# Final feed-forward layer: the down projection as seven block products for eight, in four streams

**Profiler page.** One profiled execution on the slowest core, in us unless ns is written; L12 is line 12 of the kernel. 1 busy time (PEld: TensorE's weight loads), 2 busy tenths in 40 slices (PEclk: granted clock), 3 DMA queues, 4 the chain that ended last, 5 costly groups with the idle time before them and its releaser, 6 DMA issues. The chain is left out here.

```text
span 3426.3 us, 57684 instructions
## 1 busy us (share of the span) xinstructions
PE 3315.7 (97%) x18405; PEld 2921.8 (85%) x18405; DVE 2151.2 (63%) x4448; ACT 1736.1 (51%) x4099; POOL 1399.6 (41%) x1778
## 2 busy tenths in 40 slices
PE   8999999999999999999999989999999889999999
PEld 7899788999999987788998878888787778888787
DVE  7567673555777777547887575656347775655335
ACT  3678226668777772325665453333335643433333
POOL 6465544555666765213333434443002234443000
PEclk9999999999999999999999999999999899999999
DMA  8211773111212116300000322222465122222464
GB/s 304 69 31 48 275 261 105 38 42 56 63 55 68 57 63 236 137 1 25 0 0 18 112 80 74 91 75 85 145 207 169 50 74 86 80 86 86 136 202 159
DMA packets 111989, 338.31 MB, mean 99 GB/s; under 512 B 11793, under 2 KB 40385, under 8 KB 102978
## 3 DMA queue, kind: packets, MB, share of 16 engines
q1 hardware_dynamic: 111810, 336.12, 28.4%
HBM read 274.18 MB, written 61.10 MB: 98 GB/s over the span
## 5 line engine op out<-in xcount | busy, mean ns | idle before, releaser
L2133 PE MATMUL ps<-down_high,hidden_high 128*128 128x512 f32 x688 | 268.9, 391 | 7.3 <-DVE hidden_low L2000 4.4
L2134 PE MATMUL ps<-down_low,hidden_high 128*128 128x512 f32 x688 | 267.8, 389 | 0.0
L2135 PE MATMUL ps<-down_high,hidden_low 128*128 128x512 f32 x688 | 267.7, 389 | 0.0
L1998 DVE TENSOR_TENSOR down_low<-down_raw,down_high 128x1024 fp32r<-128x1024 f32 x86 | 108.4, 1261 | 248.2 <-ACT down_high L1911 248.0
L2069 PE MATMUL ps<-columns_combined,up_high_even 128*128 128x512 f32 (+1 forms) x648 | 247.1, 381 | 12.2 <-DVE columns_combined L4174 2.8
L2070 PE MATMUL ps<-columns_combined,up_high_even 128*128 128x512 f32 (+1 forms) x648 | 246.0, 380 | 0.0
L2071 PE MATMUL ps<-columns_combined,up_low_even 128*128 128x512 f32 (+1 forms) x648 | 245.9, 380 | 0.0
L2069 PE MATMUL ps<-columns_combined,up_high_odd 128*128 128x512 f32 x616 | 240.5, 390 | 5.5 <-DVE gates L2006 5.5
L2070 PE MATMUL ps<-columns_combined,up_high_odd 128*128 128x512 f32 x616 | 240.4, 390 | 0.0
L2071 PE MATMUL ps<-columns_combined,up_low_odd 128*128 128x512 f32 x616 | 240.2, 390 | 0.0
L1911 ACT ACTIVATE down_high<-down_raw 128x1024 fp32r<-128x1024 f32 x86 | 91.1, 1060 | 284.5 <-PE ps L2135 271.8
(11 more groups left out here) (460 smaller groups left out, 10096.0 us busy)
## 6 DMA issues: line engine op xcount, KB each, us to landing
mod_weights<-in_w_mod SPq DMA_DIRECT2D x48, 1024.0 KB, 6.3
up_raw<-in_w_up SPq DMA_DIRECT2D x44, 1024.0 KB, 4.9
down_raw<-in_w_down SPq DMA_DIRECT2D x88, 512.0 KB, 3.7
hidden_columns<-hidden SPq DMA_DIRECT2D x44, 512.0 KB, 2.6
hidden_columns<-hidden_columns SPq DMA_DIRECT2D x88, 256.0 KB, 3.9
w_unit_raw<-in_w_in_b SPq DMA_DIRECT2D x22, 768.0 KB, 4.5
x_kept<-x SPq DMA_DIRECT2D x24, 512.0 KB, 2.9
group_rows<-unit_rows SPq DMA_DIRECT2D x64, 132.0 KB, 1.8
```

Source lines behind the costliest of these rows:

```text
L2133: nc.tensor.matmul(out, h_hi[to][:, t], down_hi[to][:, cols], start=begin, stop=False)
L2134: nc.tensor.matmul(out, h_hi[to][:, t], down_lo[to][:, cols], start=False, stop=False)
L2135: last = nc.tensor.matmul(out, h_lo[to][:, t], down_hi[to][:, cols], start=False, stop=(end and to == self.slot(h, f, s)))
```

**Timings so far.**

| what | value |
|---|---|
| median of 3 runs | 3432.5 us (3432.32 to 3433.84) |
| the profiled execution's own time, and its span | 3428.09 us, 3426.3 us |
| busy share PE, VectorE, ScalarE, GpSimd | 97%, 63%, 51%, 41% |
| matmuls of the whole program | 18405 |
| mean HBM traffic | 98 GB/s |
| matmuls of a down stage | 24, in 44 stages of this layer |

**Task.**

```python
def conv_ffn(h, w_up, conv_w, conv_b, w_down):
    u = h @ w_up
    gate, val = u[..., :D_FF], u[..., D_FF:]
    gp = jnp.pad(gate, ((0, 0), (1, 1), (0, 0)))
    gate = gp[:, :-2] * conv_w[0] + gp[:, 1:-1] * conv_w[1] + gp[:, 2:] * conv_w[2] + conv_b
    return (jax.nn.silu(gate) * val) @ w_down
...
        h = modulate(rmsnorm_2(x, g_pre_ffn[i]), shift_f, scale_f)
        x = x + gate_f * rmsnorm_2(conv_ffn(h, w_up[i], conv_w[i], conv_b[i], w_down[i]), g_post_ffn[i])
```

**Modification.** The down projection of the last layer alone becomes one level of Strassen-Winograd. Two hidden tiles (even and odd) are taken together, so that tokens, hidden rows and output columns each fall into two halves, and a pair needs seven block products in place of eight. They run in four passes over the 11 pairs (two, two, one and two products), 44 stages again: 24 matmuls each in three passes, 12 in the third. The sums of hidden blocks are made in the up projection and stored with the tiles, once a pair. The sums of weights are made in place in the raw halves by VectorE, two stages ahead; one of them is stored to DRAM for the third pass. Raw halves have four slots. Between the passes partial results are moved or added into the eight rows of `y`, and the last additions are made by `Final`.

```diff
+class SevenDown(FeedForward):
...
+    HALF = FT // 2
+    SLOTS = 4
+    PASSES = ((0, 1), (0, 1), (1,), (0, 1))
...
+        self.s_rows = two("hidden_sums", [P, 3, 512], F32, (172,))[0]
+        self.raw_w = two("seven_weights", [P, 4, 512], F32, (112, 158, 56, 72))
+        self.raw_h = two("seven_hidden", [P, 2, 512], F32, (120, 168, 64, 80))
+        self.w_hi = two("seven_weights_high", [P, 2, 512], F32R, (126, 140))
+        self.w_lo = two("seven_weights_low", [P, 2, 512], F32R, (130, 144))
+        self.hid_hi = two("seven_hidden_high", [P, 2, 512], F32R, (134, 148))
+        self.hid_lo = two("seven_hidden_low", [P, 2, 512], F32R, (154, 178))
...
+    def load(self, sp, n):
+        core, (p, i), s = self.core, self.place(n), n % self.SLOTS
+        done, W, H = self.downs[s], self.raw_w[s], self.raw_h[s]
+        even, odd = self.w_down[2 * i].rearrange("p (c n) -> p c n", c=2), self.w_down[2 * i + 1].rearrange("p (c n) -> p c n", c=2)
+        first, later = slice(0, 512), slice(512, 1024)
+        if p == 0:
+            sp.dma_start(W[:, 0:2], even).then_inc(done.sem, 16)
+            sp.dma_start(W[:, 2:4], odd).then_inc(done.sem, 16)
+            sp.dma_start(H[:, 0], self.hidden_dram[2 * i][:, later]).then_inc(done.sem, 16)
+            sp.dma_start(H[:, 1], self.sums_dram[2 * i][:, 1]).then_inc(done.sem, 16)
+        elif p == 1:
+            sp.dma_start(W[:, 0], even[:, 1]).then_inc(done.sem, 16)
+            sp.dma_start(W[:, 1], odd[:, 1]).then_inc(done.sem, 16)
+            sp.dma_start(W[:, 2], even[:, 0]).then_inc(done.sem, 16)
+            sp.dma_start(H[:, 0], self.sums_dram[2 * i][:, 0]).then_inc(done.sem, 16)
+            sp.dma_start(H[:, 1], self.hidden_dram[2 * i][:, first]).then_inc(done.sem, 16)
+        elif p == 2:
+            sp.dma_start(W[:, 1], self.difference_dram[i]).then_inc(done.sem, 16)
+            sp.dma_start(H[:, 1], self.hidden_dram[2 * i + 1][:, first]).then_inc(done.sem, 16)
+        else:
+            sp.dma_start(W[:, 0], odd[:, 1]).then_inc(done.sem, 16)
+            sp.dma_start(W[:, 1], odd[:, 0]).then_inc(done.sem, 16)
+            sp.dma_start(H[:, 0], self.sums_dram[2 * i][:, 2]).then_inc(done.sem, 16)
+            sp.dma_start(H[:, 1], self.hidden_dram[2 * i + 1][:, later]).then_inc(done.sem, 16)
...
+    def keep_difference(self, sp, n):
+        core = self.core
+        sp.wait_ge(core.weight_sums.sem, core.weight_sums.at(self.sums_made(n + 1)))
+        sp.dma_start(self.difference_dram[n], self.raw_w[n % self.SLOTS][:, 2]).then_inc(self.difference_stored(n).sem, 16)
...
+    def early(self, n):
+        p, i = self.place(n)
+        return i if p == 2 and i < 8 else 8 + i if p == 3 else None
...
+        def store(f, f_even):
+            sp.wait_ge(core.hidden_sums.sem, core.hidden_sums.at(2 * f))
+            sp.dma_start(self.hidden_dram[f_even], cv[:, 0]).then_inc(core.stored0.sem, 16)
+            sp.dma_start(self.hidden_dram[f_even + 1], cv[:, 1]).then_inc(core.stored1.sem, 16)
+            sp.dma_start(self.sums_dram[f_even], self.s_rows[:]).then_inc(core.sums_stored.sem, 16)
...
+            if s == 0 and (not isinstance(f, int) or f > 0):
+                store(f, f - 2)
+        self.walk(sp, step)
+        sp.wait_ge(core.up_lo.sem, core.up_lo.at(3 * FT))
+        sp.wait_ge(core.products.sem, core.products.at(7 * (FT - 1)))
+        sp.wait_ge(core.stored0.sem, core.stored0.at(8 * FT - 16))
+        sp.wait_ge(core.stored1.sem, core.stored1.at(8 * FT - 16))
+        sp.wait_ge(core.sums_stored.sem, core.sums_stored.at(8 * FT - 16))
+        self.load(sp, 0)
+        self.load(sp, 1)
+        store(FT, FT - 2)
+        sp.wait_ge(core.products.sem, core.products.at(7 * FT))
+        self.load(sp, 2)
+        self.load(sp, 3)
+        for n, p, i in self.stages():
+            if n >= self.SLOTS:
+                sp.wait_ge(core.down_lo.sem, core.down_lo.at(2 * (n - self.SLOTS) + 2))
+                if n - self.SLOTS < self.HALF:
+                    kept = self.difference_stored(n)
+                    sp.wait_ge(kept.sem, kept.at(16 * (n // self.SLOTS)))
+                if n == self.HALF - 1:
+                    sp.wait_ge(core.stored0.sem, core.stored0.at(8 * FT))
+                    sp.wait_ge(core.stored1.sem, core.stored1.at(8 * FT))
+                    sp.wait_ge(core.sums_stored.sem, core.sums_stored.at(8 * FT))
+                self.load(sp, n)
+            if 0 <= n - 2 < self.HALF:
+                self.keep_difference(sp, n - 2)
+            if self.early(n) is not None:
+                core.enter(self.tail.mark)
+                self.tail.sync_early(sp, self.early(n))
+                core.enter(self.mark)
...
+    def high_of(self, act, n):
+        core, s, r, parts = self.core, n % 2, n % self.SLOTS, self.parts_of(n)
+        if n == 1:
+            act.wait_ge(core.products.sem, core.products.at(7 * FT))
+        if n >= 2:
+            self.multiplied(act, n - 2)
+        self.loaded(act, n)
+        act.activation(self.hid_hi[s][:, parts], self.raw_h[r][:, parts], ACT.Copy).then_inc(core.down_hi.sem, 1)
+        if n < 2 * self.HALF:
+            act.wait_ge(core.weight_sums.sem, core.weight_sums.at(self.sums_made(n + 1)))
+        act.activation(self.w_hi[s][:, parts], self.raw_w[r][:, parts], ACT.Copy).then_inc(core.down_hi.sem, 1)
...
+    def pair_sums(self, dve, f):
+
+        core, cv = self.core, self.cv
+        a21, a11, a22, a12 = cv[:, 0, 0:512], cv[:, 0, 512:1024], cv[:, 1, 0:512], cv[:, 1, 512:1024]
+        s1, s2, s4 = (self.s_rows[:, n] for n in range(3))
+        s3, at = a21, 2 * f - 2
+        dve.wait_ge(core.hidden.sem, core.hidden.at(f + 1))
+        need(dve, core.sums_stored, 8 * (f - 1))
+        dve.tensor_tensor(s1, a21, a22, ALU.add).then_inc(core.hidden_sums.sem, 1)
+        dve.wait_ge(core.hidden_sums.sem, core.hidden_sums.at(at + 1))
+        dve.tensor_tensor(s3, a11, a21, ALU.subtract).then_inc(core.hidden_sums.sem, 1)
+        dve.tensor_tensor(s2, s1, a11, ALU.subtract).then_inc(core.hidden_sums.sem, 1)
+        dve.wait_ge(core.hidden_sums.sem, core.hidden_sums.at(at + 3))
+        dve.tensor_tensor(s4, a12, s2, ALU.subtract).then_inc(core.hidden_sums.sem, 1)
...
+    def sums_of_weights(self, dve, n):
+        core, W, at = self.core, self.raw_w[n % self.SLOTS], self.sums_made(n)
+        self.loaded(dve, n)
+        if self.place(n)[0] == 0:
+            b11, b12, b21, b22 = (W[:, c] for c in range(4))
+            t1 = t2 = b12
+            t4 = b21
+            dve.tensor_tensor(t1, b12, b11, ALU.subtract).then_inc(core.weight_sums.sem, 1)
+            dve.wait_ge(core.weight_sums.sem, core.weight_sums.at(at + 1))
+            dve.tensor_tensor(t2, b22, t1, ALU.subtract).then_inc(core.weight_sums.sem, 1)
+            dve.wait_ge(core.weight_sums.sem, core.weight_sums.at(at + 2))
+            dve.tensor_tensor(t4, b21, t2, ALU.subtract).then_inc(core.weight_sums.sem, 1)
+        else:
+            b12, b22, b11 = (W[:, c] for c in range(3))
+            t1, t3 = b12, b22
+            dve.tensor_tensor(t3, b22, b12, ALU.subtract).then_inc(core.weight_sums.sem, 1)
+            dve.wait_ge(core.weight_sums.sem, core.weight_sums.at(at + 1))
+            dve.tensor_tensor(t1, b12, b11, ALU.subtract).then_inc(core.weight_sums.sem, 1)
+
+    def low_of(self, dve, n):
+        core, s, r, parts = self.core, n % 2, n % self.SLOTS, self.parts_of(n)
+        dve.wait_ge(core.down_hi.sem, core.down_hi.at(2 * n + 1))
+        dve.tensor_tensor(self.hid_lo[s][:, parts], self.raw_h[r][:, parts], self.hid_hi[s][:, parts].bitcast(F32), ALU.subtract)\
+           .then_inc(core.down_lo.sem, 1)
+        dve.wait_ge(core.down_hi.sem, core.down_hi.at(2 * n + 2))
+        dve.tensor_tensor(self.w_lo[s][:, parts], self.raw_w[r][:, parts], self.w_hi[s][:, parts].bitcast(F32), ALU.subtract)\
+           .then_inc(core.down_lo.sem, 1)
+
+    def first_down_low(self, dve):
+        self.sums_of_weights(dve, 0)
+        self.low_of(dve, 0)
+        self.sums_of_weights(dve, 1)
+
+    def down_vector(self, dve):
+        core, y, ps, used = self.core, self.y, self.core.ps, self.core.acc_used_dve
+
+        def fold(out, a, b, after):
+            dve.wait_ge(core.acc.sem, core.acc.at(after))
+            dve.tensor_tensor(out, a, b, ALU.add).then_inc(used.sem, 1)
+        for n, p, i in self.stages():
+            if n + 1 < 4 * self.HALF:
+                self.low_of(dve, n + 1)
+            if n + 2 < 2 * self.HALF:
+                self.sums_of_weights(dve, n + 2)
+            if p < 3 and self.last(n):
+                for t in range(4):
+                    first, later = y[:, t], y[:, 4 + t]
+                    x_bank, y_bank = ps[:, t, :], ps[:, 4 + t, :]
+                    if p == 0:
+                        dve.wait_ge(core.acc_used_act.sem, core.acc_used_act.at(t + 1))
+                        fold(later[:, 512:1024], later[:, 0:512], y_bank, 5 + t)
+                    elif p == 1:
```

(138 more changed lines are left out.)

98 lines of the change are left out of this document (added).

**Effect.** New time over old: 1.0144, so slower.

The changed kernel takes 3482.59 us in the median (3476.4 to 3493.31), beside 3433.17 us for the kernel before: a ratio of 1.0144, 95% interval 1.0132 to 1.0156. It is slower by 49 us, far above the forecast of 3429.5 us and outside its range.

What follows compares the result with a forecast made beforehand. The prediction took TensorE to bound the down projection: -29.8 us for 132 fewer matmuls, +16 start, +2 first pass, +3 folds and loads, +7 tail, about -2, rounded to -3, giving 3429.5 us, range 3417 to 3442.

Steps and rivals of the forecast that it cites:

- four things that give back the gain: Down projection: late start 16 us, first pass 2, folds and loads around the third pass 3, longer tail 7, against 29.8 gained.
- the last pair's: Start of the down projection: four pair sums behind the last hidden tile, about 0.65 us each, counted in the late start.
- forecast -9 us: Down projection without the tail: 29.8 us gained by 132 fewer matmuls, less losses of 16, 2 and 3 us.
- 16 were forecast: Start of the down projection: sums, stores and queued loads make the third stage begin near 3206, not 3190.4: 16 us lost.
- The folds behind the second pass and the third pass's loads: Around the third pass: eight VectorE folds before the next low part cost 2 us, loads beside the old rows 1 us.
- The 2 us of the first pass: First pass of the down projection: 1.83 MB per 5.4 us stage, 340 GB/s, about the queue's limit, costs 2 us.
- the stronger form: First pass: the queue sustains only 281 GB/s, so a stage takes 6.5 us, some 10 us in all; kernel near 3441 us.
- the 330 assumed: Start of the down projection: the queue moves the pair's store and the third stage's loads at some 330 GB/s.
- The end, forecast at 7 us: Last four token tiles: fold, multiply and finish take about 3.1 us each, products come 0.7 us apart; tail grows 7 us.
- The forecast of -3 us: Whole kernel: the gain and all losses sum to about -2 us, rounded to -3 as the landing may be earlier.
- The strongest way to the slower side: First pass of the down projection: queue at no more than 281 GB/s, kernel near 3441 us; slower by any way 0.25.

**Why the prediction was wrong.**

**The main cause.** The change puts four sums over the hidden pair into the up projection, on VectorE. Two of them meet GpSimd's low parts of the next weights, whose instructions they have to wait out: a pass of 0.69 us took 3.99 us and the next 2.77 us, and the four ended after 8.1 us. VectorE's next passes came behind them, and the pair's stores went out only then, 8.9 us behind the addition to the gates that VectorE makes just ahead of the sums; ScalarE, which needs the buffer of the even tile, began its pass 11.7 us behind that addition where it was 8.0. With that the next gates came late. TensorE waited for such gates 11 times, 34.1 us in the whole program, where it had been twice and 5.5 us; behind such a wait its matmuls came 0.43 us apart, its 1.2 GHz level, in place of 0.23. The last up projection grew from 441.8 to 490.7 us: 29.6 us more of TensorE idle and 19.2 us more of it busy with the same matmuls, at a granted clock of 0.95 for 0.99.

It is shown from both sides. With the four sums cut to 8 columns the kernel took 3429.11 us beside 3431.89. With all arithmetic kept, and GpSimd's last two low parts of the step made to wait for the sums, it took 3434.88 us beside 3432.09, and the up projection 444.2 us. That a late store is enough is shown too: with sums of 8 columns, 0.16 us each, placed so that the stores went out as late as in the changed kernel, one execution took 3475.2 us. The other explanation, the next weights queued behind the stores, does not carry the loss: with only the even tile's store ahead of the weights the kernel took 3477.53 us, and with all stores behind the weights 3505.54.

The Trainium skill, "SBUF — State Buffer", section "Who interferes with whom", says that a VectorE instruction with two SBUF inputs contends with a GpSimd instruction that reads SBUF, that the shared ports are an exclusive lock, and that the order of issue decides who blocks, not the shape of the operation. The traces agree: beside GpSimd's 3.62 us, begun 0.18 us earlier, a pass of 8 columns that takes 0.16 us alone took 3.47 us. The same section says that an instruction with at most one SBUF input, outside the two-port modes, does not contend; the kernel before bears this out. Its lines, from one step (timeline, start, us):

```profile
3067.18 2.55 POOL L1841 TENSOR_TENSOR up_low_odd<-up_raw,up_high_odd 128x1024 fp32r<-128x1024 f32 x1 [7.02 <-ACT up_high_odd L1885]
3067.50 2.77 DVE L1982 TENSOR_TENSOR up_raw<-up_raw 128x512 f32<-128x512 f32 x1
...
3073.27 3.51 POOL L1841 TENSOR_TENSOR up_low_odd<-up_sums,up_high_odd 128x1536 fp32r<-128x1536 f32 x1 [3.54 <-ACT up_high_odd L1885]
3075.83 0.69 DVE L2018 TENSOR_TENSOR values<-ps,gates 128x512 f32<-128x512 f32 x1 [3.62 <-PE ps L2071]
```

The pass from PSUM (`ps`) and one SBUF tile took 0.69 us beside a running GpSimd instruction; the one from two SBUF halves of `up_raw` took 2.77.

**The step that failed.** The prediction listed four things that give back the gain, and they all lay at the first down stages or later. Of the pair sums it counted only the last pair's; the ten pairs made inside the up projection were put at nothing, without a reason. They cost 48.9 us. The kernel before already had the warning, in the lines above: its second sum of weights took 2.77 us beside GpSimd, and the first, just ahead of it, 0.68.

**The down projection: 29.8 us for 132 matmuls fewer, of which 21 are given back (forecast -9 us).** The sum held: from the last up product to the last down product it took 234.3 us for 243.3. Its terms held in part. The third stage began 28.4 us behind the up projection (its low part ends at 3263.0, the up projection near 3234.6), against 14.1 us before, so 14 us were lost where 16 were forecast. The folds behind the second pass and the third pass's loads were put at 3 us: TensorE was idle for 2.3 us from 3370 to 3380 us and for 0.8 from 3400 to 3410. The 2 us of the first pass did not come. In their place stood a term that the forecast had not: behind the idle stretches the matmuls ran at a lower granted clock, 0.76 from 3263 to 3270 us, 0.95 and 0.88 in the two stretches of 10 us from 3370. With 24, 32 and 40 matmuls there, and 0.2256 us for one at full clock (399 in 90.00 us), that is about 3 us, an estimate. So the -9 came out partly because two misses cancel.

**The first pass bound by the queue.** Neither the 2 us nor the stronger form, a queue that gives no more than 281 GB/s, came out as put. The queue moved 412, 376, 364 and 316 GB/s in four stretches of 10 us from 3270 us, on average more than the 330 assumed, and TensorE was then idle for under 0.1 us in 40.

**The end, forecast at 7 us.** It grew from 7.1 to 14.1 us, as the sum of fold, multiply and finish on VectorE said: for one tile 0.61, 1.22 and 1.28 us.

**The whole without the missed step.** The forecast of -3 us was for a kernel whose up projection is untouched, and no run is quite that. With the pair sums cut to 8 columns the up projection took its old 441.8 us and the kernel 2.8 us less (ratio 0.9991, interval 0.9981 to 1.0001, so not clear of no change), but this also leaves out some 2 us of the last pair's sums, which the forecast had counted at the start. With all arithmetic kept and GpSimd held back, the up projection took 2.4 us more and the kernel 2.8 us more (ratio 1.0008, interval 0.9998 to 1.0017). So seven products for eight leave a gain of 3 us or nothing here: 132 matmuls fewer are worth 30 us of TensorE, and nearly all of it is given back in the down projection and behind it, 14 us at the start and 7 us at the end the largest parts.

**The strongest way to the slower side** was put at the queue's rate, with 3441 us. The kernel ended slower for another reason, which the range did not cover.

**What to carry to other kernels.**

Before work is added to VectorE beside a busy GpSimd, look in the timeline for what GpSimd runs in that gap. In this kernel a pass over two SBUF tiles that began behind a GpSimd instruction took what was left of that instruction, and then its own time, even when it was a pass of 8 columns. Where GpSimd's own result has slack, the cheap cure is to hold it back by a wait: here it began 3.6 us behind the addition to the gates in place of 1.8, and the kernel got back 48 us. And when an operation is followed by a store out of a buffer that is written again each step, count the time at which it ends too, not only the time that it takes: with next to no time in the sums, late stores alone cost 43 us here.

**What the runs showed of the hardware that was not expected.**

The wait does not shrink with the pass. Over two SBUF tiles, 512 columns took 3.99 us and 8 columns 3.47 beside a GpSimd instruction of 3.6 us, and alone 0.69 and 0.16.

Between two GpSimd instructions that follow each other at once, the waiting VectorE pass seems to get in. In the changed kernel GpSimd's first instruction ended at 3122.70 us and the VectorE pass at 3123.25, about its own length later; GpSimd's second instruction, begun at 3122.67, took 2.84 us where the same one took 2.40 in the kernel before, beside no pass over two SBUF tiles. The next VectorE pass then ended 0.55 us behind that one. So in these steps the two engines took turns, instruction by instruction, and neither kept the other out for longer than one instruction.
